# Weights of an encoder trunk converted to bf16 at their first use instead of in a pass ahead of the first tile

**Profiler page.** How to read it: one execution, slowest core, us unless ns; L and a number is a source line. 1 busy time by engine, 2 the same in 40 slices (tenths; PEclk the granted TensorE clock), 3 DMA queues, 4 the chain that set the end, 5 groups by cost and what they waited for, 6 DMA issues and landing times.

```text
span 10287.2 us, 116472 instructions; the slowest of 8 cores (10252.1 to 10287.2 us)
## 1 busy us (share of the span) xinstructions
PE 7312.6 (71%) x36528; PEld 3569.2 (35%) x36528; DVE 4046.4 (39%) x4088; ACT 2480.4 (24%) x4906; POOL 1415.8 (14%) x2638
## 2 busy tenths in 40 slices
PE   1066777877876777777876777777876787777866
PEld 0023333433433333333433333333433333333445
DVE  0025353343435343343435343343435343344431
ACT  0012131322312131322312131221312131231311
POOL 1101111111111111111111111111111111111110
PEclk6588888988988888888988898888988898888986
DMA  9942323223331323223332323223331323323253
GB/s 127 101 123 70 113 68 117 93 96 101 105 119 65 116 76 117 93 88 105 106 114 65 115 85 116 94 84 106 103 114 64 115 85 116 101 81 104 89 173 115
DMA packets 378769, 1037.47 MB, mean 101 GB/s; under 512 B 72611, under 2 KB 152611, under 8 KB 377926
## 3 DMA queue, kind: packets, MB, share of 16 engines
q1 hardware_dynamic: 236246, 918.28, 27.2%
q0 software_dynamic: 141936, 111.74, 7.2%
HBM read 1031.43 MB, written 106.49 MB: 111 GB/s over the span
## 4 chain that ended last, share of the span: by engine, by line
PE 62%; issue 13%; DVE 11%; ACT 6%; POOL 6%; DMA 2%; ACTq 0%; POOLq 0%; DVEq 0%; SPq 0%
PE ps L417 41%; PE ps L536 12%; DVE sbt_rstd L380 4%; POOL sbt_x L411 4%; ACT sbt_arena L691 3%; DVE sbt_h L388 3%; DVE sbt_arena L641 2%; PE ps L599 2%; PE ps L700 2%; PE ps L374 1%; POOL sbt_arena L695 1%; DMA sbt_wslot<-s_win 1%; PE ps L837 1%; ACT sbt_rs L377 1%; PE ps L682 1%
## 5 line engine op out<-in xcount | busy, mean ns | idle before, releaser
L417 PE MATMUL ps<-sbt_h,sbt_wslot 128*128 128x512 bf16 (+1 forms) x17408 | 3758.2, 380 | 1211.5 <-DVE sbt_dummy_t L265 584.8
L417 PEld LDWEIGHTS ps<-sbt_h,sbt_wslot 128*128 128x128 bf16 x17408 | 1705.3, 101 | 3257.8 <-issue 1416.5
L411 POOL TENSOR_TENSOR sbt_x<-sbt_x,sbt_m 128x512 f32<-128x512 f32 (+1 forms) x544 | 837.1, 1571 | 5485.4 <-DVE sbt_m L407 5485.3
L529 DVE TENSOR_TENSOR sbt_arena<-ps,sbt_arena 128x512 bf16<-128x512 f32 (+1 forms) x748 | 499.7, 668 | 2114.7 <-PE ps L417 1947.2
L536 PE MATMUL ps<-sbt_arena,sbt_wslot 128*128 128x512 bf16 (+1 forms) x5984 | 1244.3, 370 | 52.6 <-DVE sbt_arena L529 40.5
L641 DVE RECIPROCAL sbt_arena<-ps 64x512 f32<-64x512 f32 x256 | 858.9, 3355 | 305.6 <-PE ps L700 160.1
L374 PE MATMUL ps<-sbt_sq,sbt_ones_bf 128*128 128x512 bf16 (+1 forms) x1088 | 404.9, 443 | 806.8 <-ACT sbt_sq L384 776.4
L400 DVE COPY sbt_m<-ps 128x512 f32<-128x512 f32 (+1 forms) x544 | 363.3, 668 | 1523.5 <-ACT sbt_sq L397 1519.1
L527 ACT ACTIVATE sbt_arena<-ps 128x512 f32<-128x512 f32 (+1 forms) x748 | 432.6, 578 | 1952.1 <-PE ps L417 1934.3
L536 PEld LDWEIGHTS ps<-sbt_arena,sbt_wslot 128*128 128x128 bf16 x5984 | 570.0, 98 | 726.9 <-issue 69.9
L691 ACT ACTIVATE sbt_arena<-ps 128x128 bf16<-128x128 f32 (+3 forms) x1792 | 698.0, 437 | 363.0 <-PE ps L686 158.7
(11 more groups left out here) (109 smaller groups left out, 4133.8 us busy)
## 6 DMA issues: line engine op xcount, KB each, us to landing
sbt_wslot<-s_wgu SPq DMA_DIRECT2D x748, 512.0 KB, 3.8
sbt_wslot<-s_wdn SPq DMA_DIRECT2D x272, 704.0 KB, 4.5
sbt_wslot<-s_win SPq DMA_DIRECT2D x204, 512.0 KB, 4.2
sbt_wslot<-s_wqkv SPq DMA_DIRECT2D x204, 512.0 KB, 3.5
sbt_wslot<-s_wout SPq DMA_DIRECT2D x68, 512.0 KB, 4.3
sbt_wslot<-s_wo SPq DMA_DIRECT2D x68, 512.0 KB, 3.6
sbt_xin<-xp SPq DMA_DIRECT2D x16, 2048.0 KB, 13.5
yp<-sbt_m POOLq DMA_DIRECT2D x16, 2048.0 KB, 9.2
```

The lines of the kernel that those rows point to most:

```text
L411: P.add(ADD_ENG, lambda e, n=n: e.tensor_tensor(out=x[:, n, 0:TW], in0=x[:, n, 0:TW], in1=m[:, n, 0:TW], op=ALU.add), reads=(("x", n), ("m ...
L417: P.add("pe", lambda e: [e.matmul(psb[b][:, 0:TW], lhsT=wslot[:, s, k * 256 + half * 128:k * 256 + half * 128 + 128], rhs=rhs_fn(k), start ...
L529: P.add("dve", lambda e, bu=bu, st_=st_, jf=jf: e.tensor_tensor(out=a_act[:, jf, 0:TW], in0=psb[bu][:, 0:TW], in1=st_[:, 0:TW], op=ALU.mul ...
```

**Timings so far.**

- time, median of 2 runs: 10879.55 us (10630.23 to 11128.87)
- the profiled execution's own time: 10288.95 us
- its span, slowest core: 10287.2 us
- PE, DVE, ACT, POOL busy: 71%, 39%, 24%, 14% of the span
- queue q1, hardware_dynamic: 918.28 MB, 27.2% of 16 engines' span
- queue q0, software_dynamic: 111.74 MB, 7.2% of 16 engines' span
- HBM: read 1031.43 MB, written 106.49 MB

**Task.**

```
def rmsnorm(x, g):
    inv = lax.rsqrt(jnp.mean(xf * xf, axis=-1, keepdims=True) + NORM_EPS)
    return xf * inv * g

def swiglu_ffn(h, w_gate_up, w_down):
    g, u = jnp.split(h @ w_gate_up, 2, axis=-1)
    return (jax.nn.silu(g) * u) @ w_down

# layer 0: short_conv_mixer: b, c, xh = split(h @ w_in); u = c * xh
#          y = 3-tap causal convolution of u;  out = (b * y) @ w_out
# layer 1: attention in chunks of 64 over a band of 512 + 64 keys, 16 heads of 64,
#          relative-position bias; q, k, v = split(h @ w_qkv);  out @ w_o
# D_MODEL 1024, D_FF 2816, all weights float32 in HBM
for i in range(2):
    xp = xp + rmsnorm(mixer_i(rmsnorm(xp, pre)), post)
    xp = xp + rmsnorm(swiglu_ffn(rmsnorm(xp, pre), w_gate_up[i], w_down[i]), post)
# the same for xs; outputs: xp, xs, new convolution states, new K/V rows
```

**Change tried.** The conversion pass ahead of the first tile is gone. The first time that a piece is asked for, GpSimd issues a DMA that converts it from float32 in HBM straight into the weight slot, and SyncE writes the slot back to the bf16 scratch tensor; every later time SyncE loads it from there, as before. All 96 first uses fall in the first tile. The write-back is a reader of the slot, so the slot's next load waits for it as well as for the matmuls. In GpSimd's queue a conversion now stands where its piece is first asked for, between GpSimd's other instructions.

```
@@ -276,33 +276,6 @@
     P.add("dve", lambda e: e.tensor_copy(out=ident_bf[:], in_=ident[:]), reads=("ident",), writes=("ident_bf",))
 
     checkpoint("setup0")
-    conv_order = ["win0", "wout0", "wgu0", "wdn0", "wqkv", "wo", "wgu1", "wdn1"]
-    for name in conv_order:
-        t = w_d[name]
-        if name.startswith("wdn"):
-            npieces = 8
-
-            def fn(e, name=name, t=t):
-                r = []
-                for i in range(8):
-                    src = bass.AP(t, i * 128, [[D, 128], [128 * D, NFC], [1, 128]])
-                    dst = wscr[name].ap()[i].rearrange("p (k c) -> p k c", k=NFC)
-                    r.append(e.dma_start(out=dst, in_=src))
-                return r
-        else:
-            C = t.shape[1]
-            npieces = C // 256
-
-            def fn(e, name=name, t=t, C=C, npieces=npieces):
-                r = []
-                for i in range(npieces):
-                    src = bass.AP(t, i * 256, [[C, 128], [128 * C, 8], [1, 256]])
-                    dst = wscr[name].ap()[i].rearrange("p (k c) -> p k c", k=8)
-                    r.append(e.dma_start(out=dst, in_=src))
-                return r
-        if "convw" in skip and name != "win0":
-            continue
-        P.add("pool", fn, writes=(("wscr", name),), slot="cv_" + name, ndma=npieces)
     checkpoint("convw")
 
     b = P.bank()
@@ -337,16 +310,29 @@
 
     wstate = {"i": 0}
 
+    converted = set()
+
     def wload(name, piece):
         s = wstate["i"] % NSLOT
         wstate["i"] += 1
+        t = w_d[name]
         if name.startswith("wdn"):
             dst = wslot[:, s, 0:NFC * 128]
+            src32 = bass.AP(t, piece * 128, [[D, 128], [128 * D, NFC], [1, 128]])
+            dst3 = dst.rearrange("p (k c) -> p k c", k=NFC)
         else:
+            C = t.shape[1]
             dst = wslot[:, s, 0:2048]
-        src = wscr[name].ap()[piece]
-        P.add("sp", lambda e: e.dma_start(out=dst, in_=src), reads=(("wscr", name),), writes=(("wslot", s),),
-              slot=f"w{s}")
+            src32 = bass.AP(t, piece * 256, [[C, 128], [128 * C, 8], [1, 256]])
+            dst3 = dst.rearrange("p (k c) -> p k c", k=8)
+        scr = wscr[name].ap()[piece]
+        key = ("wscr", name, piece)
+        if key not in converted:
+            converted.add(key)
+            P.add("pool", lambda e: e.dma_start(out=dst3, in_=src32), writes=(("wslot", s),), slot=f"wc{s}")
+            P.add("sp", lambda e: e.dma_start(out=scr, in_=dst), reads=(("wslot", s),), writes=(key,), slot=f"wb{s}")
+        else:
+            P.add("sp", lambda e: e.dma_start(out=dst, in_=scr), reads=(key,), writes=(("wslot", s),), slot=f"w{s}")
         return s
 
     evac_rr = [0]
```

**Outcome.** The changed kernel is faster. Over all timed runs its median is 10735.92 us (9984.11 to 11066.08, 12 runs), and that of the kernel before 11153.7 us (10480.96 to 11508.1, 10 runs). In many executions the cores of one die, or of both, got a lower clock and took longer, so whole times are compared here where all eight cores kept their clock, and spans and rows further down are of a die that kept it, unless a lower clock is named.

What follows compares the result with a forecast made beforehand. Conversions were taken as DMA-bound and moved into the first tile; its terms gave about 965 us against 1104, near 830 at best. Taking 900 saved about 200 us, giving 10650 us from the timed runs' middle, range 10080 to 10930.

Steps and rivals of the forecast that it cites:

- The preamble's removal: Ahead of the first tile: the arena store no longer waits behind conversions until 558 us; first pieces ready at about 80 us.
- The write-back term: First tile's weight pieces: writing back 51 MB adds some 150 us, 1.5 to 2.1 us a piece, to DMA-bound conversion.
- The rest of the sum: First tile: start 80 us, conv mixer 110, projection and norms 65 twice, QKV 80, attention 70, norms 30 and 35.
- the case that the write-back rides along free: First tile: if write-back costs nothing extra, or conversion into SBUF runs faster, it ends near 830 us, not 965.
- The strongest rival: First tile: one piece in flight, 15 us or more each; tile 1500 us, total 11300; slower by over 2%: 0.08.

**Why the prediction had the direction and mechanism right and the size too small.**

**The main cause.** Before, 96 weight conversions stood ahead of the first tile: GpSimd issued them until 529 us, a store that the first tile needs landed behind them at 558, and the first tile took 545 us more. Done at first use they run under the first tile, which ends at 799 us instead of 1105. Everything behind it takes nearly the same (9166 against 9183 us at the same clock). That is the gain of 306 us, 3.0%, by executions with all cores at one clock (9984 to 9990 us against 10289 and 10299).

**Overlap and route were separated.** Four kernels, median spans of the die that kept its clock:

| | conversion ahead of the first tile | conversion at first use |
|---|---|---|
| HBM to scratch in HBM, then load | 10268 to 10283 us | 10119 and 10129 us |
| HBM to slot, written back to scratch | 10294 and 10302 us | 9967 to 9977 us |

The route alone gains nothing, the overlap alone about 150 us, both together about 300 (from the middle of before, 10275). The route pays only with the overlap, because then the slot is filled by the conversion itself and nothing has to be read back in the first tile.

**The preamble's removal (predicted, right).** The forecast was that the arena store no longer stands behind the conversions and the first pieces are ready at 80 us. The first of them were used at 54.7 us. GpSimd's in-order queue did hold back the conv mixer's loads group by group, and PE stood still 13 to 14 us in each of its last three groups; the stage took 101 us where 110 was said.

**The write-back term (wrong, the step that failed).** The prediction priced a weight piece in the first tile at the time of the old conversion, 4.6 us for a gate/up piece and 7.5 for a down piece, and then added the write-back as time of its own, 1.5 and 2.1 us a piece, 150 us in all. That charges the write to HBM twice, because the old conversion already contained it. Both kernels write 106.49 MB to HBM. With the pass kept ahead of the first tile but sent through the weight slots with a write-back, 39.91 MB were converted in 400 us, by the pass of before 39.33. In DMA busy time the write-back was there (26.4% of 16 engines for 39.52 MB, near the rate that the prediction used), yet conversion fell from 105.6% to 93.6%, and the sum rose to 120% with no loss of rate. So a stretch at a share of 1.05 was not at a ceiling of the share. Nor is the write-back small by itself: a pass that only converted into the slots ended at 393 us, the one with the write-back at 529. The difference of 136 us is near the 150 that were charged; what was wrong is the time that it was added to.

**A second misreading, the other way.** The 4.6 us came from 113 GB/s between 100 and 205 us, but that rate holds both queues. From 100 to 200 us 2.31 of 11.4 MB were loads, and over 100 to 500 us the conversions alone ran at 98 GB/s, 5.3 us for a gate/up piece and 7.3 for a down piece. By these, with nothing added, a feed-forward of 22 and 8 pieces comes to 176 us. It was priced at 215 and took 170. So the double charge made it about 50 us too long, and the misread rate took some 15 of that back.

**The rest of the sum.** It gave 965 us for the end of the first tile, and 799 was measured. The two feed-forwards are 90 of these 166 us. The rest is waits rounded up elsewhere: 25 us at the start, 9 for the conv mixer, 12 for the output projection and norms behind it, 9 for QKV, 16 for the projection and norms after attention, 10 at the end, less 5 where norms and attention took longer than said. The prediction had named a first tile of about 830 us, for the case that the write-back rides along free, and then took 900, between the two.

**What the rate is set by.** Count each core's bytes to and from HBM: two units for a float32 read, one for a bf16 write or read. The totals in saturated stretches are 301 GB/s in the pass of before, 298 in the pass through slots, 304 in the first 120 us of the changed kernel's feed-forward (12.46 x 2 + 11.54 = 36.5 MB), 305 with conversion at first use by the old route, and, in passes run by themselves, 297 with every piece written back twice and 313 with plain loads. Over other stretches the same kernels show 317 and 323 (conversion at first use by the old route, 222 to 434 and 690 to 880 us) and 288 (the changed kernel, 220 to 378 us, with the feed-forward's end in it), so the sum is the same to about a tenth and no better. The DMA share went from 1.00 to 1.20, so it isn't the constant. The first feed-forward took 219 us by the old route and 170 by the new, with HBM bytes of 4 to 3, and one more slot changed nothing (a first tile of 806 us against 799). That HBM is the place where these bytes are held up is argued from the sums; no run shows it directly. The Trainium skill's page "HBM Reference", section "Specifications (TRN2)", gives about 358 GB/s as the effective share of a core when both cores of a pair stream. The traces here stay below that, at 297 to 323 GB/s, and whether it is this shared limit is not shown, since no run had fewer cores active. Conversion alone, with nothing written back, reached only 273 GB/s.

**The write-back isn't free against not writing.** With it put off to the second tile the first tile ended at 736 us instead of 799, and the gate/up matmuls no longer waited at all. That is at least 63 us, at a granted clock of 0.81 in that stretch, against 0.93 in the changed kernel, so the full price is open.

**The strongest rival (wrong).** The fear was that GpSimd's order and the held slots leave one piece in flight at a time, at 15 us or more each, and that the first tile takes 1500 us. It did not come true: in the first feed-forward a 512 KB conversion landed 11.9 us after its issue, while pieces finished every 5 us. With a fifth slot the rate stayed the same (197 and 198 GB/s in the same window), so four were enough.

**The time.** The forecast subtracted 200 us from the middle of two timed runs that lay 500 us apart, 10650 us with a range of 10080 to 10930. That the measured median, 10736 us, is inside it is luck: it lies 750 us above the times with all cores at their clock, 9984 to 9990 us. These lie below the range, whose lower end was only about the forecast saving below the profiled execution of before, 10289 us, so a larger saving had no room in it. The gain of 306 us was half as large again as forecast, and it fell where the prediction had put its largest chance (faster by over 2%: 0.48).

**What to carry to other kernels.**

A conversion pass ahead of the work can be hidden under the first use, and the first use then runs at the pace of the transfers; the gain is at most the shorter of the two, less what they can't share, here 306 us where the pass took 529 and the first tile 545. When a transfer is rerouted, count the bytes at the scarce place on both routes: here a write-back behind a conversion that used to write there itself added nothing, while a read-back that was harmless before delayed the work. Before a piece's time is taken from a window's rate, take out what other queues moved in it. Before extra DMA busy time is priced as time, ask whether the queues' shares can overlap: 1.05 was no ceiling here, 1.20 was reached at the same rate.

**What the runs showed of the hardware that was not expected.**

- With all eight cores doing the same, traffic between a core and HBM levelled off at 297 to 323 GB/s, reads and writes added, for mixes as different as float32 reads with bf16 writes and plain 4 KB-row loads (313). Only conversion into SBUF with nothing written back stayed lower, at 273.
- The same conversion took 10.7 us of 16 engines' time per MB into HBM (105.6% of 400 us for 39.33 MB), 9.4 into SBUF with a write-back beside it (93.6% for 39.91 MB), and 9.1 into SBUF alone (124.8% of 300 us for 41.01 MB).
- A summed DMA share of 1.25 was seen (conversion alone), and 1.18 to 1.20 with write-backs; so the share is no utilisation that ends at 1.
